# Attention over blocks of two interleaved key tiles, wider value products and a second unnormalised first chunk in a hybrid decoder block

### What does this kernel compute?

```python
h = _rmsnorm(x, attn_norm_w[l])
(hq, hf, hi, hg, sq, sk, sv, dq, dk, dv, gate_logits) = _split_cols(h @ w_in[l])

def stick_breaking_mixer(q, k, v):           # 8 heads of 64
    ...
    def block(args):
        z = jnp.einsum('bhqd,bhkd->bhqk', qb, kh) * SB_DH ** -0.5
        mask = pos[None, :] < t[:, None]
        log_1mb = jnp.where(mask, jax.nn.log_sigmoid(-z), 0.0)
        later = lax.cumsum(log_1mb, axis=3, reverse=True) - log_1mb
        w = jnp.where(mask, jnp.exp(jax.nn.log_sigmoid(z) + later), 0.0)
        return jnp.einsum('bhqk,bhkd->bhqd', w, vh)

# differential attention, per head of 2 x 64
logits = jnp.einsum('bhmqd,bhmkd->bhmqk', qb, kh) * DA_DH ** -0.5 + bias
p = jax.nn.softmax(jnp.where(dist >= 0, logits, -jnp.inf), axis=-1)
w = p[:, :, 0] - lam_full * p[:, :, 1]
```

### What does the change do?

- The values of the recurrence and of stick-breaking attention are made 512 columns at a time in place of 256, where all four units are there (`BOTH`): chunks 2 to 7, and key tiles 2 to 7. The values of differential attention stay in halves.
- Chunk 1 goes through its value product unnormalised and in plain fp32 too, as chunk 0. The order of normalising becomes 2, 3, 0, 4, 1, 5, 6, 7.
- Stick-breaking attention works in 20 steps in place of 32: the first and the last key tile alone, the other six in blocks of two, whose keys are interleaved (even keys in one tile, odd keys in the other). The sum over later keys is one product on the sum of the two tiles; GpSimd adds them, and VectorE takes the nearer tile's part off by hand.
- Its logits are plain fp32 matmuls per head, on 64 rows each, in place of three fp32r products on both heads at once. The split of keys and queries into high and low parts goes, the mask is added by VectorE and no longer by a matmul, and the high part of the weights is copied by ScalarE and no longer by GpSimd.
- The halo logits of differential attention: 16 plain fp32 matmuls with 32 stationary columns each, every head in its own group of 32 output rows, in place of 24 fp32r ones into 16 rows. Its elementwise work runs on 128 partitions in place of 16, and its addition of the two halves is done by the matmul with `pick`.

```diff
-OWN_FIRST, OWN_BETWEEN = 3, 4
-X_SLOT = (0, 1, 2, 3, 4, 1, 0, 2)
-NORMS = (1, 2, 3, 0, 4, 5, 6, 7)
+RAW_CHUNKS = 2
+OWN_FIRST, OWN_BETWEEN = 4, 3
+X_SLOT = (0, 1, 2, 3, 4, 2, 3, 0)
...
+def value_order(b):
+
+    if b == HG:
+        return [(half, i) for i in range(NT) for half in ((LEFT, RIGHT) if i < RAW_CHUNKS else (BOTH,))]
+    if b == DA:
+        return [(half, i) for half in (LEFT, RIGHT) for i in range(NT)]
+    return [(LEFT, i) for i in range(2)] + [(BOTH, i) for i in range(2, NT)] + [(RIGHT, i) for i in range(2)]
+
+
+def value_cols(half):
+    return slice(0, 4 * P) if half == BOTH else slice(2 * P * half, 2 * P * (half + 1))
...
+        for half in [half for half, i in value_order(HG) if i == q]:
+            add("V", (HG, half, q), ("in", W_IN["hv"] + 2 * (half == RIGHT)), KT if q >= RAW_CHUNKS else 2 * KT)
...
+def key_rows(j):
+
+    if j in (0, NT - 1):
+        return slice(P * j, P * (j + 1))
+    first = P + 2 * P * ((j - 1) // 2) + (j - 1) % 2
+    return slice(first, first + 2 * P - 1, 2)
...
+SB_BLOCKS = ((0,), (1, 2), (3, 4), (5, 6), (7,))
+NB = len(SB_BLOCKS)
+SB_STEPS = HEADS * NB
+MASKED = 2
...
+                if k < SB_STEPS and k % NB >= MASKED:
                     act.wait_ge(s["z_ok"], k + 1)
                     at_least(act, s["w_lo"], k - NZ + 1)
-                    act.activation(zc[:, k % NZ], bank(4 + k % 2)[:, 0:2 * NQ], ACT.Copy).then_inc(s["zc_ok"], 1)
+                    out = of_tiles(zc[:, k % NZ], k).rearrange("p t (h q) -> p t h q", h=2)
+                    act.activation(out, logits(k), ACT.Copy).then_inc(s["zc_act"], 1)
...
+                i = k - W_EXP
+                if 0 <= i < SB_STEPS:
+                    act.wait_ge(s["w_ok"], i + 1)
+                    at_least(act, s["pv_ok"], i - NW + 1)
+                    act.activation(of_tiles(w_hl[:, i % NW, 0], i), w, ACT.Copy).then_inc(s["w_hi"], 1)
...
+                        total = e[:, k % NE, tiles_in(k) - 1]
+                        if tiles_in(k) == 2:
+                            pool.tensor_tensor(total, total, e[:, k % NE, 0], ALU.add).then_inc(s["both_ok"], 1)
+                            pool.wait_ge(s["both_ok"], paired(k))
+                        if k >= NS:
+                            last_use(pool, k - NS)
+                        copy(sp_hl[:, k % NS, 0], total).then_inc(s["sp_hi"], 1)
                         pool.wait_ge(s["sp_hi"], k + 1)
-                        pool.tensor_tensor(sp_hl[:, k % NS, 1], e[:, k % NE], f32(sp_hl[:, k % NS, 0]),
+                        pool.tensor_tensor(sp_hl[:, k % NS, 1], total, f32(sp_hl[:, k % NS, 0]),
                                            ALU.subtract).then_inc(s["sp_lo"], 1)
...
+                    if k % NB < MASKED:
+                        dve.wait_ge(s["z_ok"], k + 1)
+                        dve.wait_ge(s["sb_const_in"], 32)
+                        at_least(dve, s["w_lo"], k - NZ + 1)
+                        n = tiles_in(k)
+                        mask = negmask[:, k % NB:k % NB + n].rearrange("p t (o q) -> p t o q", o=1).to_broadcast([P, n, 2, NQ])
+                        dve.tensor_tensor(z.rearrange("p t (h q) -> p t h q", h=2), logits(k), mask, ALU.add).then_inc(s["zc_dve"], 1)
+                    logits_wait(dve, k)
                     at_least(dve, s["sp_lo"], k - NE + 1)
-                    dve.tensor_scalar(e[:, k % NE], zc[:, k % NZ], EXP_CAP, None, ALU.min).then_inc(s["cap_ok"], 1)
+                    at_least(dve, s["near_ok"], paired(k - NE))
+                    dve.tensor_scalar(e_k, z, EXP_CAP, None, ALU.min).then_inc(s["cap_ok"], 1)
+                i = k - TRI + 1
+                if 0 <= i < SB_STEPS and tiles_in(i) == 2:
+                    dve.wait_ge(s["both_ok"], paired(i))
+                    dve.tensor_tensor(zc[:, i % NZ], zc[:, i % NZ], e[:, i % NE], ALU.subtract).then_inc(s["near_ok"], 1)
                 i = k - TRI
-                if 0 <= i < K:
+                if 0 <= i < SB_STEPS:
                     dve.wait_ge(s["tri_ok"], i + 1)
-                    dve.tensor_tensor(zc[:, i % NZ], zc[:, i % NZ], bank(6)[:, 0:2 * NQ],
-                                      ALU.subtract).then_inc(s["sarg_ok"], 1)
+                    at_least(dve, s["near_ok"], paired(i))
+                    z_i = of_tiles(zc[:, i % NZ], i)
+                    later = bank(6)[:, 0:2 * NQ].rearrange("p (o n) -> p o n", o=1).to_broadcast([P, tiles_in(i), 2 * NQ])
+                    dve.tensor_tensor(z_i, z_i, later, ALU.subtract).then_inc(s["sarg_ok"], 1)
                 i = k - W_LO
...
-                return pe.matmul(bank(g % BANKS)[:, cols], x_of(0)[:, k], raw_of(unit)[:, k], start=k == 0, stop=k == KT - 1,
+                return pe.matmul(bank(g % BANKS)[:, cols], x_of(q)[:, k], raw_of(unit)[:, k], start=k == 0, stop=k == KT - 1,
...
-                    mm = product(pe, ps_g[:, 0:2 * P], hT[:, part, 0, rows], hT[:, part, 1, rows], w_hi, w_lo, first, last)
+                    tiles = 4 if half == BOTH else 2
+                    w_hi, w_lo = (W[:, slot:slot + tiles, w, part] for w in range(2))
+                    mm = product(pe, ps_g[:, 0:tiles * P], hT[:, part, 0, rows], hT[:, part, 1, rows], w_hi, w_lo, first, last)
...
-                    z, k_u, tile = bank(4 + k % 2)[:, 0:2 * NQ], k01[:, u % 2], slice(P * j, P * (j + 1))
-                    mm = product(pe, z, k_u[:, 0, tile], k_u[:, 1, tile], q_bd[:, u % 2, 0], q_bd[:, u % 2, 1], True, j > 1)
-                    if j < 2:
-                        mm = pe.matmul(z, masks[:, 0], negmask[:, j], start=False, stop=True, skip_group_check=True)
+                    else:
+                        logits_wait(pe, k - 1)
+                    for n, j in enumerate(SB_BLOCKS[b]):
+                        for h in range(2):
+                            rows = slice(DH * h, DH * (h + 1))
+                            mm = pe.matmul(bank(4 + h)[:, NQ * n:NQ * (n + 1)], k_sb[rows, u % 2, key_rows(j)], q_sb[rows, u % 2],
+                                           start=True, stop=True, skip_group_check=True)
...
-                        mm = pe.matmul(later, masks[:, 2 if j == 0 else 4], sp_hl[:, i % NS, part], start=False,
-                                       stop=(j == NT - 1), skip_group_check=True)
+                        mm = pe.matmul(later, masks[:, 1 if i % NB == 0 else 3], sp_hl[:, i % NS, part], start=False, stop=False,
+                                       skip_group_check=True)
                     mm.then_inc(s["rest_ok"], 1)
                 i = k - TRI
...
-                        mm = pe.matmul(later, masks[:, 1 if j == 0 else 3], sp_hl[:, i % NS, part],
-                                       start=(j == 0 and part == 0), stop=False, skip_group_check=True)
+                        mm = pe.matmul(later, masks[:, (0, 2, 2, 2, 4)[b]], sp_hl[:, i % NS, part], start=b == 0 and part == 0,
+                                       stop=b == NB - 1 and part == 1, skip_group_check=True)
...
-                        for u in range(HEADS):
-                            mm = product(pe, T0[:, cols], hq[:, u, 0], hq[:, u, 1], keys(u)[:, 0, cols], keys(u)[:, 1, cols],
-                                         u == 0, u == HEADS - 1)
+                        for part in range(2):
+                            for u in range(HEADS):
+                                rows = slice(HALO_ROWS * u, HALO_ROWS * (u + 1))
+                                mm = pe.matmul(T0[rows, cols], hq[:, u], f32(keys(u)[:, part, cols]), start=part == 0, stop=part == 1,
+                                               skip_group_check=True)
...
-                        mm = pe.transpose(bank(7)[:, 16 * i:16 * (i + 1)], lgh[:, P * i:P * (i + 1)], ident[0:16, 0:16])
+                        mm = pe.matmul(bank(7)[:, 8 * i:8 * (i + 1)], lgh[:, P * i:P * (i + 1)], pick, start=True, stop=True,
+                                       skip_group_check=True)
```

More of the change, by code:

```diff
@@ L68 @@
 HG, SB, DA = range(3)
+LEFT, RIGHT, BOTH = range(3)
 W_IN = {"hq": 0, "hf": 4, "hv": 8, "hg": 12, "sq": 16, "sk": 20, "sv": 24, "dq": 28, "dk": 32, "dv": 36, "gate": 40}
@@ L173, in last_unit @@
     if kind == "V":
-        return 2 if args[2] == NT - 1 and part == parts - 1 else 0
+        b, half, i = args
+        ends = {(HG, BOTH, NT - 1): 4, (SB, BOTH, NT - 1): 2, (SB, RIGHT, 1): 2, (DA, LEFT, NT - 1): 2,
+                (DA, RIGHT, NT - 1): 2}
+        return ends.get(args, 0) if part == parts - 1 else 0
     if kind in ("F", "K"):
@@ L226, in is_plain, with tiles_in, paired @@
 def is_plain(g):
-    return GROUPS[g][0] == "V" and GROUPS[g][1][0] != SB
+    kind, args = GROUPS[g][:2]
+    return (kind == "V" and args[0] != SB) or (kind == "K" and args[0] == SB)
 HI_GROUPS = [g for g, group in enumerate(GROUPS) if group[0] in "VK" and not is_plain(g)]
+def key_rows(j):
[3 more added lines that the diff above has]
+    return slice(first, first + 2 * P - 1, 2)
+def tiles_in(k):
+    return len(SB_BLOCKS[k % NB])
+def paired(k):
```

(85 more changed lines are left out.)

319 lines of the change are left out of this document (144 added, 175 removed).

### What did one profiled run look like?

How to read it: one execution, slowest core, us unless ns; L and a number is a source line. 1 busy time by engine, 2 the same in 40 slices (tenths; PEclk the granted TensorE clock), 3 DMA queues, 4 the chain that set the end, 5 groups by cost and what they waited for, 6 DMA issues and landing times.

```text
span 628.2 us, 10896 instructions; the slowest of 8 cores (624.1 to 628.2 us)
## 1 busy us (share of the span) xinstructions
PE 600.8 (96%) x4318; PEld 552.7 (88%) x4318; DVE 278.3 (44%) x574; ACT 231.3 (37%) x507; POOL 191.7 (31%) x186
## 2 busy tenths in 40 slices
PE   4789999999999999999999999999999999999996
PEld 4789897889999888989999888988899999999995
DVE  3866304445483167777600011155442225444544
ACT  3643223444222155665611111121523134544445
POOL 0000082222040578667640400121100211445542
PEclk9999999999999999999999999999999999999999
DMA  8862237001010131021011321898779999999000
GB/s 256 224 249 68 69 103 232 34 34 34 1 67 2 73 135 34 34 67 35 2 34 34 101 101 67 213 339 236 202 232 328 326 319 345 342 316 344 29 1 35
DMA packets 25730, 89.49 MB, mean 142 GB/s; under 512 B 2968, under 2 KB 3992, under 8 KB 25680
## 3 DMA queue, kind: packets, MB, share of 16 engines
q1 hardware_dynamic: 25680, 88.80, 44.4%
HBM read 88.24 MB, written 0.54 MB: 141 GB/s over the span
## 4 chain that ended last, share of the span: by engine, by line
PE 81%; DVE 9%; DMA 3%; ACT 3%; issue 2%; SPq 0%; ACTq 0%; DVEq 0%
PE ps L1483 26%; PE ps L431 15%; PE ps L433 15%; PE ps L432 15%; DMA conv<-in_conv 2%; PE ps L1588 1%; PE ps L1742 1%; DMA raw<-in_weights 1%; PE ps L1598 1%; PE ps L1663 1%; DVE xr L1392 1%; PE ps L1763 1%; PE ps L1492 1%; DVE xr L1367 1%; DVE sb_w L1321 1%
## 5 line engine op out<-in xcount | busy, mean ns | idle before, releaser
L431 PE MATMUL ps<-W,hT 128*128 128x256 f32 x368 | 106.5, 289 | 4.2 <-ACT v_plain L867 3.7
L433 PE MATMUL ps<-W,hT 128*128 128x256 f32 x368 | 103.8, 282 | 0.0
L432 PE MATMUL ps<-W,hT 128*128 128x256 f32 x368 | 103.6, 282 | 0.0
L766 POOL TENSOR_SCALAR W<-raw 128x1024 fp32r<-128x1024 f32 x20 | 21.2, 1061 | 188.3 <-PE ps L433 188.3
L431 PE MATMUL ps<-hT,W 128*128 128x512 f32 x192 | 77.0, 401 | 0.0
L433 PE MATMUL ps<-hT,W 128*128 128x512 f32 x192 | 76.1, 396 | 0.0
L432 PE MATMUL ps<-hT,W 128*128 128x512 f32 x192 | 76.0, 396 | 0.0
L431 PEld LDWEIGHTS ps<-W,hT 128*128 128x128 f32 x368 | 69.5, 189 | 6.0 <-ACT v_plain L867 4.2
L432 PEld LDWEIGHTS ps<-W,hT 128*128 128x128 f32 x368 | 69.4, 189 | 0.4 <-issue 0.2
L433 PEld LDWEIGHTS ps<-W,hT 128*128 128x128 f32 x368 | 69.0, 188 | 0.0
L1483 PEld LDWEIGHTS ps<-h_own,raw 128*128 128x128 f32 x480 | 56.2, 190 | 2.7 <-issue 2.3
(11 more groups left out here) (270 smaller groups left out, 1211.4 us busy)
## 6 DMA issues: line engine op xcount, KB each, us to landing
raw<-in_weights SPq DMA_DIRECT2D x82, 512.0 KB, 8.0
raw_w<-in_weights SPq DMA_DIRECT2D x35, 512.0 KB, 13.7
raw_k<-in_weights SPq DMA_DIRECT2D x23, 512.0 KB, 15.4
xr<-in_x SPq DMA_DIRECT2D x8, 512.0 KB, 10.5
raw_a<-in_weights SPq DMA_DIRECT2D x8, 512.0 KB, 16.7
da_bias<-bias_rows SPq DMA_DIRECT2D x4, 448.0 KB, 9.6
raw_v<-in_weights SPq DMA_DIRECT2D x2, 512.0 KB, 16.4
sb_mask_raw<-in_sb_masks SPq DMA_DIRECT2D x1, 580.0 KB, 5.9
```

What stands on the lines that cost most here:

```text
L431: eng.matmul(out, a_hi, b_hi, start=start, stop=False, skip_group_check=True)
L432: eng.matmul(out, a_hi, b_lo, start=False, stop=False, skip_group_check=True)
L433: return eng.matmul(out, a_lo, b_hi, start=False, stop=stop, skip_group_check=True)
L766: return pool.tensor_scalar(out_ap, in_ap, 1.0, 0.0, ALU.mult, ALU.add)
```

### How fast was the old version?

| | before |
|---|---|
| time, median of 3 runs | 630.68 us (630.23 to 631.27) |
| the profiled execution's own time | 629.95 us |
| its span, slowest core | 628.2 us (cores 624.1 to 628.2) |
| PE (TensorE matmul) busy | 600.8 us, 96% |
| DVE (VectorE) busy | 278.3 us, 44% |
| ACT (ScalarE) busy | 231.3 us, 37% |
| POOL (GpSimd) busy | 191.7 us, 31% |
| granted TensorE clock | 0.995 to 0.998 of full speed |
| chain that ended last, by engine | PE 81%, DVE 9%, DMA 3%, ACT 3% |

### What was predicted before the run?

The prediction took TensorE, busy 96% of the span, to set the end. Its terms, 1 + 7.7 + 3.5 + 1 + 4 - 2, made about 15 us less, all on TensorE's path: 615.5 us, range 607 to 625.

### Faster or slower?

The kernel now needs 2.8% less time.

The changed kernel takes 613.3 us (613.1 to 613.6) against 630.7 before: ratio 0.9724, 95% interval 0.9705 to 0.9743, so 2.8% or 17.4 us faster. It lies 2 us from the forecast of 615.5 and inside its range. In some executions of the experiments a die had a lower clock, from 407 us on where it was profiled, so whole times are given of the other executions and the kernels are compared mainly by where their stages start, with the cores of such a die left out of the last column of the table.

What follows compares the result with a forecast made beforehand.

Steps and rivals of the forecast that it cites:

- TensorE sets the end, and matmuls are counted by their starts: Whole kernel: TensorE busy 96% of the span at full clock; 256 columns cost about 115 ns, 512 cost 227 ns.
- the wide products: Value products of recurrence and stick-breaking: 288 pairs merged into wide products bring about 1 us.
- The start: First stage: TensorE waits 6.7 us for evacuations and issue; second raw chunk adds 1.6 us of matmuls; net 4 us gained.
- gives VectorE time to get ahead: First stage: the second raw chunk lets VectorE get ahead, the reason given for the net 4 us gained.
- The products with masks: Stick-breaking: 56 fewer tri and rest matmuls, 6.7 us gained.
- The logits: Stick-breaking logits: 360 ns a tile becomes about 246 if heads overlap, 3.5 us gained; 8 fewer mask matmuls, 1 us.
- The wait of 2 us put against it: Stick-breaking: VectorE keeps almost all its work per tile while TensorE's share shrinks, so some waits open, 2 us back.
- The halo products: Differential attention: 5.5 us before; 16 plain ones 3.6 us if four column groups overlap, 14 in sequence; 1 us gained taken.
- the rest: Terms outside start and stick-breaking: wide value products, 1 us gained, and halo products, 1 us gained.

### Why was the prediction right, and which of its terms were not?

**The main cause.** The kernel went from 630.7 to 613.3 us for two reasons of nearly equal size, both on TensorE, which sets the end before and after. In the first stage TensorE no longer stands still: on the slowest core it was idle 7.4 us between 8 and 62 us, and is idle 0.3 us now; with the old first stage put back into the changed kernel the first gate product comes 7.1 us later (87.3 in place of 80.2 us), and the lead is still missed by 7.5 us at the end of the attention. And the stick-breaking stretch has 56 products with masks fewer, because 20 blocks replace 32 steps: the stretch went from 126.0 to 119.1 us, and by starts these products went from 16.9 to 10.5 us of it. The blocks of two were not undone by a run of their own; their share is read from the traces.

**TensorE sets the end, and matmuls are counted by their starts: held.** That two products of 256 columns cost what one of 512 does was read from the rate of starts (115 and 227 ns), not from the records' durations (282 and 397 ns, by which the 288 merged pairs would have brought 48 us). With the wide products undone the first halo product came 1.3 us later; forecast 1.

**The start, forecast at 4 us net: too small.** It gave 6.1 us between the two kernels and 7.1 with it undone alone, of which 0.6 is the wide products'. I had summed the waits that had a name, 6.7 us, and taken off the 1.6 us of extra plain matmuls and a reserve. This term was mis-sized, for two reasons: all but 0.3 us of the idle time went, and the waits cost more than themselves. Seven of eight cores ran at half the clock (1.2 GHz) for a while after a wait of 2.5 or 2.8 us, with products 213 ns apart in place of 120; that is 1.5 us, and it ended with the waits. The row that I counted at full clock was of the one core whose clock had not fallen. On the median core 78.7 us lie before, and 72.2 now, between the first product and the first gate product. The parts, estimated from the traces: 5.4 us less idle time (5.7 to 0.3), 1.5 of clock, 0.8 because each of about five waits shows 0.16 us too short (a record lasts 0.28 us, the next is due after 0.12) and 0.6 of wide products, less 1.6 of extra plain matmuls, are 6.7; measured 6.5.

The reason given, that a second raw chunk "gives VectorE time to get ahead", is neither shown nor refuted. With the old first stage and the splits of three weight units moved from VectorE to the idle GpSimd, the first gate product came 3.2 us later; but beside GpSimd two of VectorE's sums took 4.5 us in place of 1.1, so of the 3.7 us taken off it 3.4 came back. What is seen is that the second raw chunk is work of TensorE that needs neither a split weight nor a normalised chunk: 64 records of 0.112 us, 7.2 us, lie where it waited.

**The products with masks, forecast at 6.7 us: held.** 56 of them at 120 ns are 6.7 us. The 8 matmuls that added the mask are another 1.0 us, booked below with the logits.

**The logits, forecast as 3.5 us gained and 1 us for the mask's matmuls: wrong in sign.** The two heads do overlap, 0.23 to 0.25 us a tile as forecast. But each of the 20 blocks costs 0.37 us more, on going over to matmuls of half height and back: 0.27 until the next product starts and 0.10 in that product. I had left this out, though the trace of before had some of it: six half-height matmuls took 0.89 us where three pairs at 0.23 would be 0.70. With these, 8 blocks at 0.62 and 12 at 0.87 us make 15.4 us, against 32 x 0.36 + 8 x 0.12 = 12.5 before: about 2.9 us lost. Two runs bear this out. With the logits computed twice the stretch grew by 7.3 us, 0.23 a pair, so the rest is indeed paid once a block. With fp32r matmuls on the full height it was 2.4 us shorter, and 3.3 us on cores that never wait in it (115.6 against 119.0 us); by the counts above it should be 15.4 less 11.5, 3.9 us. The Trainium skill, "TensorEngine Tiling (Array Packing)", section "Tiling Modes", states that changing the tiling mode drains the TensorEngine; by that rule every block would pay twice, once each way, and the trace agrees: the half-height matmuls start 0.09 us late and what follows them loses the other 0.28.

**The wait of 2 us put against it: did not come.** VectorE's load did not rise: it was busy 67.6 us of the stretch before and 63.7 us after, 54% and 53% of it. TensorE's named waits in the stick-breaking stretch fell from 1.6 us (two groups of 0.8) to 0.4, and by 1.4 to 2.1 us with the 0.16 us that each hides. The stretch then adds up to 6.7 - 2.9 + 1.4 to 2.1, so 5.2 to 5.9 us, measured 6.9; where the last microsecond comes from stays open.

**The halo products, forecast at 1 us gained with the groups overlapping: about right.** By their own count they went from 24 x 0.23 = 5.5 to 3.6 us, so 1.9 us, and of the lead of the whole stretch from the first of them to the last attention-times-values product 1.4 us is left. The 8 small turns that follow now are plain matmuls over 128 rows: 16 records from 401.5 to 403.2 us against 8 from 419.2 to 419.8, so they take 1.1 us more, and TensorE's idle time in this stretch is 0.5 us less on the median core. Neither was tried alone.

**What came out right by luck.** Start, stick-breaking and the rest were forecast as 4, 9.2 (with the wait taken off) and 2, and came as 6.1, 6.9 and about 3. The misses of the first two nearly cancel, and this is why the total was only 2 us off. Within stick-breaking the logits missed by about 7 us one way, and the wait by 3 to 4 us the other. The spread between the slowest core and the median core also fell by about 1 us; why, stays open. It stays open too what each single wait of the first stage was worth, and whether the second raw chunk or the new order of chunks and loads did more, since they were undone together.

### What carries over to other kernels?

Price a matmul by the distance between starts in a stretch where TensorE is full, never by the duration of its record; merging two into a wider one then brings little, and removing one brings all of it. Overlapped half-height or narrow matmuls are worth collecting into few, long runs: going over and back cost 0.37 us each time here, 0.10 of it in the product behind. Where TensorE idles while inputs are being normalised and split, give it a product that can take the raw input and scale the result afterwards, and measure the idle time of the stage, not only the waits that have a name, and the granted clock on every core: the slowest core was here the one that did not show the lower clock.

### What did the runs show of the hardware that was not expected?

- A run of half-height plain fp32 matmuls among full-height ones costs 0.27 us beyond its pairs (0.52 us for one pair, 0.77 for two, 1.24 for four), and the two products behind it take 0.10 us longer (0.34 in place of 0.24).
- After a wait of 2.5 or 2.8 us in the first stage TensorE's granted clock fell to 0.5 on seven of eight cores, and products of 256 columns started 213 ns apart in place of 120; with no such wait it fell on none.
- Beside GpSimd's splits (2.6 us each) an addition of 512 columns took VectorE 2.03 us in place of 0.68, and one of 256 columns 2.45 in place of 0.43.
- Matmuls of different row or column groups overlap also when the program lists a group's own matmuls one behind the other: 16 matmuls of 512 columns in four column groups took 3.57 us alternated and 3.61 us in sequence, and a block of two tiles in two row groups 0.77 and 0.78 us.
